# Twelve experts in turns of two and twenty in turns of four, with more context tiles in the added turn

## What was changed

The first 12 experts go in six turns of two, the other 20 in five turns of four. The added quad has eight gate and up pieces of the context's tiles 16 to 19, whose two units are now loaded within that turn, and no down pieces. Only tiles 20 and 21 (four pieces) stand after the last expert. The norm of x, its transposes and its sums of squares are put between the last two context tiles and between the pieces of the last down product, which has other banks of PSUM for its first three pieces. The context's products and the experts' are the same in number of weights. Left out below: the waits of the added turn, and the branches that give it 8 pieces where the other quads have 12.

```diff
@@ -26,7 +26,7 @@
 EXPERTS = GROUPS * PER_GROUP
 FF = 512
 PLACES = 64
-PAIRS, QUADS = 8, 4
+PAIRS, QUADS = 6, 5
 EX_TURNS = PAIRS + QUADS
 AHEAD = (1, 0, 0)
 ORDERED = 2 * PAIRS
@@ -82,11 +82,11 @@
 EARLY = (8, 16)
 FFN_UNITS = NCHUNK + (NCHUNK + 1) // 2
 U_FFN = [0] * 5
-EARLY_TILES = 18
-EARLY_PIECES = 52
+EARLY_TILES = FTILES
+EARLY_PIECES = 60
 U_QUADS = U_MOE + 6 * PAIRS - 1
-U_FFN[0] = U_QUADS + 15 * QUADS
-U_FFN[1] = U_FFN[0] + 5
+U_FFN[0] = U_QUADS + 15 * QUADS - 1
+U_FFN[1] = U_FFN[0] + 3
 U_ATT = U_FFN[1] + FFN_UNITS + 2
 U_ATTO = U_ATT + 6
 U_FFN[2] = U_ATTO + 4
@@ -255,7 +255,7 @@
                 return None
             if i < PAIRS:
                 return U_MOE + 6 * i + 2 * j + half - ((i, j, half) > AHEAD)
-            return U_QUADS + 15 * (i - PAIRS) + (1, 3, 6, 8, 11, 13)[2 * j + half] + pair
+            return U_QUADS + 15 * (i - PAIRS) + (1, 3, 6, 8, 10 + (i < EX_TURNS - 1), 12 + (i < EX_TURNS - 1))[2 * j + half] + pair
 
         def expert_cols(n, e):
 
@@ -277,13 +277,13 @@
 
             c = s // 2
             if f == 0:
-                return U_FFN[0] + c - 8 if c > 7 else U_QUADS + 15 * (c // 2) + 5 * (c % 2)
+                return U_FFN[0] if c == NCHUNK - 1 else U_QUADS + 15 * (c // 2) + 5 * (c % 2)
             return U_FFN[f] + c + 2 * ((c > 4) + (c > 8))
 
         def down_units(f, p):
 
             if f == 0:
-                return tuple(U_FFN[0] + 3 + j if p == 2 else U_QUADS + 15 * (2 * p + j) + 10 for j in range(2))
+                return tuple(U_FFN[0] + 1 + j if p == 2 else U_QUADS + 15 * (2 * p + j) + 10 for j in range(2))
             return tuple(U_FFN[f] + (5, 11, 15)[p] + j for j in range(2))
 
         def place_of(q):
@@ -331,8 +331,8 @@
         def early(q):
 
             u, r = q // 12, q % 12
-            if u == QUADS:
-                return u, 4 * u + r // 2, r % 2, None
+            if q >= EARLY_PIECES - 4:
+                return QUADS, 4 * QUADS + (r - 8) // 2, r % 2, None
             if r < 8:
                 return u, 4 * u + r % 4, r // 4, None
             return u, None, None, r - 8
@@ -606,7 +606,7 @@
                     n, a = U_QUADS + 15 * u + 5 * (block // 2), block // 2
                     half = UNIT // 2
                     load(n, lambda: tuple((unit_of(n)[:, h * half:h * half + half], ffn_up_2[0, 2 * u + h][:, a * half:a * half + half]) for h in range(2)))
-                if block == 4:
+                if block == 4 and u < QUADS - 1:
                     whole_unit(down_units(0, u // 2)[u % 2], early_down_2[u])
 
             def overfull_units():
@@ -641,8 +641,6 @@
             for i in range(1, EX_TURNS):
                 at = first_expert(i)
                 expert_units(i, [sp.value_load(order[0:1, at + e:at + e + 1], min_val=0, max_val=EXPERTS - 1) for e in range(experts_in(i))])
-            gate_up(up_unit(0, 16), 0, 8)
-            gate_up(up_unit(0, 18), 0, 9)
             def ffn_units(f, of):
 
                 for p in range(3):
@@ -1055,24 +1053,36 @@
                 early_round(q + 4)
                 early_round(q + 5)
                 expert_silu(i)
-                for j in range(4, 10):
-                    early_piece(q + j, j < 10)
+                more = 10 if i < EX_TURNS - 1 else 6
+                for j in range(4, more):
+                    early_piece(q + j, True)
+                if i == EX_TURNS - 1:
+                    early_piece(q + 6, False)
                 expert_turned(i)
-                early_piece(q + 10, False)
-                early_piece(q + 11, False)
-                early_round(q + 12)
-                early_round(q + 13)
+                early_piece(q + more + (i == EX_TURNS - 1), False)
+                if i < EX_TURNS - 1:
+                    early_piece(q + 11, False)
+                early_round(q + more + 2)
+                early_round(q + more + 3)
                 expert_out(i)
             early_piece(EARLY_PIECES - 4, True)
             early_piece(EARLY_PIECES - 3, True)
             round_piece(EARLY_PIECES)
+            for t in range(TT):
+                if t:
+                    act.wait_ge(moe_done, 1)
+                    act.wait_ge(norm_sq, TT * 4 + 1)
+                else:
+                    act.wait_ge(x_ready, x_sums(EX_TURNS - 1, 0))
+                act.activation(part(11264, D), x[:, t, :], ACT.Square, accum_out=ss[:, t:t + 1]).then_inc(norm_sq, 1)
             early_piece(EARLY_PIECES - 2, False)
+            link(act.activation(small[:, 82:83], eps[:], ACT.Sqrt))
+            for t in range(TT):
+                act.wait_ge(norm_sq, TT * 4 + t + 1)
+                act.activation(std[:, t:t + 1], ss[:, t:t + 1], ACT.Sqrt, bias=eps[:], scale=1.0 / D).then_inc(norm_std, 1)
             act.wait_ge(piece_done, EARLY_PIECES - 1)
             round_piece(EARLY_PIECES + 1)
-            act.wait_ge(moe_done, 1)
-            norm_stats(4, x, squares=part(10240, TT, D), halves=(0,))
             early_piece(EARLY_PIECES - 1, False)
-            norm_stats(4, x, squares=part(10240, TT, D), halves=(1,))
 
             def round_next(q):
                 if follows(q + SLOTS):
...
@@ -1158,28 +1168,20 @@
                     norm_hi(use, c, shift, xs[:, c, 0], un[:, c])
 
             round_piece(EARLY_PIECES + 2)
+            act.wait_ge(fm_turned, 2)
+            act.activation(un, hi[:, :, :], ACT.Square).then_inc(rms_sq, 1)
+            act.activation(xT, hi[:, :, :], ACT.Copy).then_inc(fm_copied, 1)
             round_piece(EARLY_PIECES + 3)
-            for tile in range(EARLY_TILES, FTILES):
-                if tile == 20:
+            for d in range(KC):
+                if d == 1:
                     act.wait_ge(rms_ms, 4)
-                    act.activation(rstd_x, hi[:, 0, 0:T], ACT.Sqrt, bias=eps[:], scale=P / D).then_inc(rms_std, 1)
-                act.wait_ge(piece_done, up_q(0, tile, 0) + 1)
-                act.wait_ge(h_mul, tile - 1)
-                act.activation(sg[:, tile % 2], lo[:, 2 * (tile % 2), 0:T], ACT.Silu).then_inc(g_silu, 1)
-                round_next(up_q(0, tile, 0))
-                if tile == 18:
-                    act.wait_ge(fm_turned, 2)
-                    act.activation(xT, hi[:, :, :], ACT.Copy).then_inc(fm_copied, 1)
-                early_hidden(tile)
-                if tile == 18:
-                    act.wait_ge(fm_copied, 2)
-                    act.activation(un, xT, ACT.Square).then_inc(rms_sq, 1)
-                round_next(up_q(0, tile, 1))
-            for d in range(KC):
+                    act.activation(rstd_x, lo[:, 3, 0:T], ACT.Sqrt, bias=eps[:], scale=P / D).then_inc(rms_std, 1)
                 round_next(down_q(0, 2, d))
-                act.wait_ge(piece_done, up_q(0, FTILES - 1, 1) + 1)
-                norm_hi(1, d, mod[:, 0, 0, 0], xs[:, d, 0], un[:, d])
+                if d >= 3:
+                    norm_hi(1, d - 3, mod[:, 0, 0, 0], xs[:, d - 3, 0], un[:, d - 3])
                 squares(0, d, E_FFN[0] + 4 * KC)
+            for c in range(KC - 3, KC):
+                norm_hi(1, c, mod[:, 0, 0, 0], xs[:, c, 0], un[:, c])
             deviation(0)
 
             def att_round(q):
@@ -1747,8 +1749,10 @@
                     pe.wait_ge(xn_lo, KC)
                 pe.wait_ge(piece_lo, 2 * q + 2)
                 if d is None:
-                    if a == 0 and tile % 4 < 2 and u:
+                    if a == 0 and tile % 4 < 2 and 0 < u < QUADS:
                         pe.wait_ge(ev_done, KC * u)
+                    if u == QUADS and tile % 4 == 0:
+                        pe.wait_ge(h_mul, tile - 1 + a)
                     if u == QUADS and tile % 4 == 1:
                         pe.wait_ge((g_silu, h_mul)[a], tile)
                     if u < QUADS and a == 0 and tile % 4 >= 2:
...
@@ -2017,37 +2024,37 @@
                         downs(f, EARLY.index(s))
                 downs(f, 2, stats)
 
-            for tile in range(EARLY_TILES, FTILES):
-                pe.wait_ge(h_mul, tile - 1)
-                for a in range(2):
-                    q = up_q(0, tile, a)
+            def last_down(d, chunks):
+
+                q = down_q(0, 2, d)
+                if chunks[0] == 0:
                     pe.wait_ge(piece_lo, 2 * q + 2)
-                    for k in range(KC):
-                        late_step(q, lo[:, 2 * (tile % 2) + a, 0:T], k, KC, xs)
-                if tile == 18:
-                    pe.wait_ge(h_mul, tile)
-                    pe.wait_ge(xg_ready, TT)
-                    for t in range(TT):
-                        for c in range(KC):
-                            ins = pe.transpose(hi[:, c // 2, (c % 2) * T + t * P:(c % 2) * T + t * P + P], x[:, t, c * P:c * P + P], ident)
-                    ins.then_inc(fm_turned, 1)
-                if tile == 19:
-                    pe.wait_ge(rms_sq, 4)
-                    for c in range(KC):
-                        ins = mm(hi[:, 0, 0:T], means[:, 1, :], un[:, c, :], c == 0, c == KC - 1)
-                    ins.then_inc(rms_ms, 1)
```

(99 more changed lines are left out.)

## The computation

```python
def hierarchical_moe(h, ...):                  # cut
    ...                                        # two experts and their weights for each token
    for e in range(N_EXPERTS):                 # 32
        hid = jax.nn.silu(t @ w_gate[e]) * (t @ w_up[e])      # 1024 -> 512
        y = y + combine[:, e:e + 1] * (hid @ w_down[e])       # 512 -> 1024

def macaron_ffn(xs, g, shift, scale, gate, w_gate, w_up, w_down):
    return xs + 0.5 * gate * swiglu(modulate(xs, g, shift, scale), w_gate, w_up, w_down)

    # second_block, first layer
        x_lat = macaron_ffn(x_lat, norm_g[i, 0], m[0], m[1], m[2], ...)
        if ctx_live:
            x_ctx = macaron_ffn(x_ctx, norm_g[i, 0], mc[0], mc[1], mc[2], ...)
```

## The kernel as it stood

| | before |
|---|---|
| time, median of 3 runs | 2085.83 us (2085.72 to 2088.5) |
| the profiled execution | 2083.22 us, span 2081.4 us |
| TensorE busy | 1977.9 us, 95% of the span |
| VectorE busy | 1251.6 us, 60% |
| ScalarE busy | 883.2 us, 42% |
| read from HBM | 537.43 MB, 259 GB/s over the span |
| granted TensorE clock, mean | 0.986 |

### One profiled run, no edit

One profiled execution on the slowest core, in us unless ns is written; L12 is line 12 of the kernel. 1 busy time (PEld: TensorE's weight loads), 2 busy tenths in 40 slices (PEclk: granted clock), 3 DMA queues, 4 the chain that ended last, 5 costly groups with the idle time before them and its releaser, 6 DMA issues. The chain is left out here.

```text
span 2081.4 us, 32074 instructions
## 1 busy us (share of the span) xinstructions
PE 1977.9 (95%) x13086; PEld 1588.2 (76%) x13086; DVE 1251.6 (60%) x1925; ACT 883.2 (42%) x1341; POOL 48.3 (2%) x56
## 2 busy tenths in 40 slices
PE   7899999999998888889999999989999999999998
PEld 7887798644445665669888888578888888888887
DVE  5977545431113333437777734877778777877776
ACT  4545444311012222227544522665446454545444
POOL 1000000000000000000000100010001000000000
PEclk9999999999999999999999999999999999999999
DMA  9549963799999999997442832054546355666331
GB/s 386 223 176 420 384 249 142 298 382 422 421 421 414 412 420 417 417 421 279 172 187 104 312 146 80 11 217 188 202 159 267 122 233 199 236 269 257 150 124 51
DMA packets 75973, 540.59 MB, mean 260 GB/s; under 512 B 8544, under 2 KB 8736, under 8 KB 12976
## 3 DMA queue, kind: packets, MB, share of 16 engines
q1 hardware_dynamic: 74016, 531.66, 64.0%
q0 software_dynamic: 1520, 6.46, 0.8%
q10 hardware_dynamic: 288, 0.39, 0.1%
HBM read 537.43 MB, written 1.05 MB: 259 GB/s over the span
## 5 line engine op out<-in xcount | busy, mean ns | idle before, releaser
L1330 PE MATMUL lo<-xs,wp 128*128 128x512 f32 (+1 forms) x3392 | 588.9, 335 | 0.3 <-DVE xs L2900 0.2
L1330 PEld LDWEIGHTS lo<-xs,wp 128*128 128x128 f32 x3392 | 511.5, 188 | 74.9 <-issue 1.4
L1001 ACT ACTIVATE wp<-ring 128x1024 fp32r<-128x1024 f32 (+1 forms) x328 | 337.9, 1031 | 247.8 <-PE hi L1330 141.0
L2758 DVE TENSOR_TENSOR wp<-ring,wp 128x1024 fp32r<-128x1024 f32 (+1 forms) x328 | 390.1, 1189 | 7.4 <-ACT wp L1001 6.9
L1330 PE MATMUL hi<-hs,wp 128*128 128x256 f32 (+1 forms) x1842 | 313.9, 331 | 1.3 <-DVE hs L3106 1.1
L1330 PEld LDWEIGHTS hi<-hs,wp 128*128 128x128 f32 x1842 | 273.4, 189 | 38.5 <-DVE hs L3106 1.4
L1330 PE MATMUL lo<-ring,scratch 128*64 128x512 f32 (+1 forms) x1520 | 249.9, 594 | 14.8 <-DMA ring<-in_moe_w_up_dram 8.3
L1330 PEld LDWEIGHTS lo<-ring,scratch 128*64 128x64 f32 (+1 forms) x1520 | 78.4, 123 | 170.9 <-issue 161.5
L2765 DVE TENSOR_TENSOR ring_r<-ring,home 128x1024 fp32r<-128x1024 f32 x52 | 63.0, 1224 | 127.8 <-ACT home L1009 127.8
L1009 ACT ACTIVATE home<-ring 128x1024 fp32r<-128x1024 f32 x52 | 53.9, 1053 | 182.5 <-DMA ring<-in_ffn_up_dram 70.0
L1330 PE MATMUL hi<-xs,home 128*128 128x256 f32 x576 | 105.4, 287 | 9.4 <-DVE ring_r L2765 7.0
(11 more groups left out here) (495 smaller groups left out, 2705.1 us busy)
## 6 DMA issues: line engine op xcount, KB each, us to landing
ring<-in_ffn_up_dram SPq DMA_DIRECT2D x110, 1024.0 KB, 7.5
ring<-in_mod_w_dram SPq DMA_DIRECT2D x72, 1024.0 KB, 10.5
ring<-in_moe_w_up_dram SPq DMA_DIRECT2D x64, 1024.0 KB, 14.3
ring<-in_moe_w_down_dram SPq DMA_DIRECT2D x64, 1024.0 KB, 15.0
ring<-in_moe_w_gate_dram SPq DMA_DIRECT2D x62, 1024.0 KB, 11.7
ring<-in_ffn_w_down_dram SPq DMA_DIRECT2D x32, 1024.0 KB, 9.9
ring<-in_w_in_dram SPq DMA_DIRECT2D x20, 1024.0 KB, 14.1
ring<-in_ffn_w_down_dram SPq DMA_DIRECT2D x20, 768.0 KB, 6.1
```

The lines of the kernel that those rows point to most:

```text
L1001: act.activation(wp[:, q % SLOTS, 0, k:k + w.shape[1], :], w, ACT.Copy).then_inc(piece_hi, 2 // len(parts))
L1330: return pe.matmul(dst, lhsT, rhs, start=start, stop=stop, **kw)
L2758: tt(wp[:, q % SLOTS, 1, k:k + w.shape[1], :], w, wp[:, q % SLOTS, 0, k:k + w.shape[1], :].bitcast(F32), ALU.subtract).then_inc(piece_lo, ...
```

## Measured

About level: a run takes 0.2% more time than it did.

| | before | after |
|---|---|---|
| time, median of 20 runs | 2088.47 us | 2092.1 us |
| ratio to before, 95% interval | 1 | 1.002 (1.0011 to 1.0029) |
| the profiled execution | 2083.22 us, span 2081.4 us | 2089.73 us, span 2087.8 us |
| mean granted TensorE clock | 0.986 | 0.979 |
| TensorE busy | 1977.9 us | 1959.8 us |

The kernel became slower by 0.2%, where 0.6% faster was forecast. One of the twenty runs after took far longer than all others and is left out of the ratio.

The account below looks back on a forecast made before the run. Transfers were taken to bound the experts' stage and TensorE the stretch after it. 10.0 - 23.7 = -13.7 us, with some 2 us taken off for the norm of x; predicted 2074 us, range 2069 to 2080 us.

Parts of the forecast that it names:

- What bounds each stage: Transfers pace the experts, TensorE busy 61.16 of 72 us and DMA full at 417 GB/s; after the last expert TensorE does.
- The last expert ends 10.0 us later: Two units of tiles 16 to 19 load ahead of the last expert's, each 2.10 MB or 5.0 us at 417 GB/s.
- costs the saturated stage nothing: In the experts' stage, turning two pairs into a quad adds no weights to transfer and makes room for TensorE.
- The 23.7 us of moved pieces: Eight of twelve gate and up pieces leave the TensorE-bound stretch after the experts for the fifth quad, with 11 us slack.
- 2 us off for the norm: Norm of x after the last expert: less TensorE work hides its chain; loss of 0 to 6 us at the next network.
- The slower way that I named: Before the network of x, TensorE stands still over 14 us; a 20 us loss gives 2092 us; chance of slower 0.05.
- The sum: Whole kernel: 10.0 us added less 23.7 us removed, -13.7 us, then some 2 us taken off for the norm of x.

## Review

### Why the prediction was wrong

The main cause: one piece of the context's work gives a slot of the ring back to the in-order transfer queue, and the change puts it behind the experts' second product (in the branches of the added turn that the diff leaves out). The queue then stands for 31.8 us on that slot, 13.2 before, and in 20 us the engines move 4.70 MB less than they could, 11.2 us of a stage that the transfers bound. With this piece and its neighbour alone put back ahead of the product, the changed kernel takes 2076.14 us, 0.9943 of before (0.993 to 0.9957), where the change as made takes 1.002. With only the two corresponding pieces moved behind the product in the kernel before, that kernel takes 1.0058 of before (1.0043 to 1.0074).

Point by point:

- **What bounds each stage was right.** The transfer engines are full (about 420 GB/s) in nearly all of the experts' stage, before and after. The Trainium skill, in "DMA: Bandwidth & Descriptors", section "Where 436 GB/s comes from", gives 435 GB/s as the ceiling of the fabric; the trace stays just under it. For transfers from HBM the same section has a lower limit bind, about 358 GB/s; this kernel's transfers from HBM, on one core, run above it at some 420, and the measurement decides.
- **"The last expert ends 10.0 us later" is the step that failed.** It counted bytes: two more units of 2.10 MB ahead of the last expert's. The experts' last product ended 25.9 us later (958.6 us, 932.7 before), and the first context piece behind it came 26.3 us later. Of these 26.3, 10.0 are the two units and 11.2 the standing queue, which the forecast put at nothing: it asked how many bytes go ahead of the last expert, and not what gives their slots back. 1.8 us were lost between 590 and 910 us, mostly in a dip at the first quad (0.76 MB by the sums of the stretches of 10 us). The last 3.3 us are not the change's: at 590 us the profiled execution of after is already 1.40 MB behind, as its first expert starts at 407.52 us and not at 404.13, in a part of the program that was not changed. The kernel before with only the two pieces moved also starts it late, at 407.21 us.
- **Regrouping "costs the saturated stage nothing" was wrong by a little.** With two pairs fewer the first quad comes earlier; the first unit of its experts' up weights is issued at 595.24 us, 18 us behind the unit ahead of it (the context's up weights), when the first context pieces have given a slot back, and the transfers fall to 329 GB/s in 590 to 600 us (419 before), 0.90 MB or 2.1 us. In both profiles with the two pieces put back ahead of the product it is 5 us. The kernel before has a like wait at its own first quad (the context's up weights issued at 630.65 us, the experts' at 650.21) and loses little by it, 408 GB/s from 630 to 660 us; why it loses less was not tested.
- **The 23.7 us of moved pieces were right in direction and too large by 5.8.** From the first context piece behind the experts to the first result of the network of x it is 71.7 us before and 53.8 after. I took 2 us off for the norm and allowed up to 6. TensorE is idle for 4.5 of the 50 us from 960 to 1010 us after, 0.9 before: 1.78 us ahead of the transposes of x, waiting for a hidden tile from VectorE, and 2.30 us behind the last down pieces, where VectorE is busy 10.00 of 10 us.

The view by stretches of after there, and TensorE's timeline with the two waits:

```profile
990.00:1000.00 10.00, 8.41 (x71) 8.20 (x69) 10.00 (x16) 7.78 (x13) 4.38 (x5) 1.00 0.69 264
```

```profile
977.53 1.97 PE L2042 MATMUL hi<-mats,x 128*128 128x128 f32 x16 [1.78 <-DVE scratch L2777]
...
1000.71 0.67 PE L1332 MATMUL lo<-scratch,means 128*128 128x256 f32 x2 [2.30 <-POOL scratch L710]
```

The second wait names a sum of squares on GpSimd; that one waited for a square on ScalarE, and the square for VectorE's addition of a down piece, so that VectorE sets the pace there (in the timelines of the two, at 999.37 and 998.88 us, after waits of 1.60 and 1.04 us).

- **The slower way that I named, that the chain of the norm of x does not fit behind four pieces and TensorE stands still for over 14 us, was not what happened.** From the last addition to x to the last normed chunk it takes 35.5 us (969.66 to 1005.14), 52.2 before, and costs a few us, not over 14.
- **The sum.** Forecast: +10.0 - 23.7 + 2 = -11.7 us. In the traces, at the start of the network of x: +26.3 - 17.9 = +8.4 us, of which 3.4 are there before the first expert; the other 5.0 agree with the 4.2 us of the ratio. With the two pieces put back the ratio gives -12 us, about the forecast, but the agreement is partly luck: counted from the first expert's product, its two profiles start that network after 599.5 and 598.5 us, 599.9 before, which is 0.4 to 1.4 us less and not 12.

The Trainium skill, "Perfetto Trace Analysis", section "Optimization Strategy", says that repeated gaps on the engine that should be saturated can mean too little memory for the next tile, in number of buffers or size of tiles. The trace agrees that the gap, a single one here, was a wait for a buffer; but the ring has six in each of these kernels, and the wait for this slot went from 31.8 to 14.9 us by the place of two pieces alone.

What stays open: the ratios put the change and the kernel with the two pieces put back 16 us apart, the marks in their profiles, counted from the first expert's product to the network of x, only 5.5 to 6.5 us; the larger dip takes back 3.0 of the 11.2. The five runs of the latter lie between 2074.91 and 2084.5 us, the first profile fell on the slowest of them, and which part of the kernel makes that spread was not found. That the placing of the two pieces makes the wait is shown both ways; how much of the 16 us is this wait is not.

### What to carry to other kernels

When work is moved in a kernel that loads through a ring by one in-order queue, write beside each unit which instruction gives its slot back and which later unit needs that slot: counting bytes and busy time shows nothing of a release that goes behind work which itself needs units from behind that slot. What such a wait costs shows in the engines: waits of 13.2 and 14.9 us on that slot left them full, and one of 31.8 us cost 11.2. Here two pieces of about 3 us each, in a wrong place, took back some 11 us by the transfers, and 12 us by the time where they alone were moved. Where turns differ in content, check that the last one releases at the same points as the others.

### What the runs showed of the hardware

The experts' products, 32 matmuls in groups of four side by side, took 3.64 us while TensorE ran at a granted 0.99, and 6.0 to 6.3 us in the stretches after the waits, granted 0.64 to 0.66. TensorE's timeline after:

```profile
911.38 3.64 PE L1332 MATMUL lo<-ring,scratch 128*32 128x512 f32 x32 [1.54 <-DMA ring<-in_moe_w_up_dram]
...
921.58 6.16 PE L1332 MATMUL lo<-ring,scratch 128*32 128x512 f32 x32 [6.56 <-DMA ring<-in_moe_w_up_dram]
...
941.79 6.29 PE L1332 MATMUL lo<-ring,scratch 128*32 128x512 f32 x32 [7.44 <-DMA ring<-in_moe_w_down_dram]
...
952.62 6.00 PE L1332 MATMUL lo<-ring,scratch 128*32 128x512 f32 x32 [4.54 <-DMA ring<-in_moe_w_down_dram]
```

So the three products that came after waits of 4.54 to 7.44 us for transfers ran mostly at the lower of TensorE's two levels (1.2 of 2.4 GHz), 2.4 to 2.7 us longer each, and the one after 1.54 us at the higher. The first of the three stands right ahead of the two context pieces of which the second gives the slot back, so that its 2.5 us are part of the 31.8 us for which the queue stood; no run separates them. The other two cost little: the last product ended at 958.6 us, and the remainder of the context's next piece, which TensorE also needs and whose weights ScalarE began to round when they had landed (957.56 us), was begun on VectorE at 958.72 us.
